# Casting FFN weights to bf16 in DRAM: later in the DeltaNet stage, four pairs of blocks at a time

### What is the reference?

```python
xn = rmsnorm(x, g_pre_mix)
(hg_q, hg_f, hg_i, hg_gate, gdn_qkv, gdn_z, gdn_a, gdn_b, mem_q, gates) = _split_in(xn @ w_in)
o_hg = hgrn2_chunked(...)                      # branch 1
qkv, conv_new = causal_conv(gdn_qkv, conv_buf, w_conv)
gq, gk, gv = jnp.split(jax.nn.silu(qkv), [GDN_QK, 2 * GDN_QK], axis=-1)
o_gdn, s_gdn_new = gdn_chunked(l2norm(gq) * GDN_DK ** -0.5, l2norm(gk), gv, beta, glog, s_gdn)
o_mem = ...                                    # branch 3, cross-attention
merged = g_hg * (o_hg @ w_br_hg) + g_gdn * (o_gdn @ w_br_gdn) + g_mem * (o_mem @ w_br_mem)
h = x + rmsnorm(merged @ w_out, g_post_mix)
gate, up = jnp.split(rmsnorm(h, g_pre_ffn) @ w_ffn_in, 2, axis=-1)    # w_ffn_in 1024 x 5632
ff = (jax.nn.silu(gate) * up) @ w_ffn_out                             # w_ffn_out 2816 x 1024
y = h + rmsnorm(ff, g_post_ffn)
```

### What does the change do?

Before, block j (from 1 on) issues the pairs 3j-3 to 3j-1, and block 8 the last one. After, block j (from 2 on) issues the pairs 4j-8 to 4j-5, and block 7 the last two. The place within a block and all else stay.

```diff
@@ pool_gdn, st_g(j)
             if j == 0:
                 for i in range(4):
                     e.dma(wz[:, 2 * i:2 * i + 2, :], w_gd[:, 3, 2 * i:2 * i + 2, :]).then_inc(*g_wz.up(i))
                 e.dma(crow[:, :, :, :], st_conv_in).then_inc(*g_crow.up("crow"))
-            for k in range(max(3 * j - 3, 0), min(3 * j, 22)):
+            for k in range(max(4 * j - 8, 0), min(4 * j - 4, 22)):
                 e.dma(w_ffn_in_h[k], w_ffn_in[k]).then_inc(*c_in.up(k))
                 e.dma(w_ffn_out_h[k], w_ffn_out[128 * k:128 * k + 128, :]).then_inc(*c_out.up(k))
```

### Where does the old version spend its time?

The page is one execution under the profiler, slowest core; times in us unless marked ns, Lnnn a source line. Parts: engine busy times, 40 slices in busy tenths (PEclk is TensorE's granted clock), DMA queues, the critical chain, the costliest instruction groups (busy, mean ns, idle before and its releaser), DMA issues.

```text
span 1667.1 us, 27902 instructions; the slowest of 8 cores (1651.8 to 1667.1 us)
## 1 busy us (share of the span) xinstructions
PE 1461.1 (88%) x11414; PEld 909.4 (55%) x11414; DVE 821.5 (49%) x1327; ACT 721.4 (43%) x1400; POOL 546.9 (33%) x582
## 2 busy tenths in 40 slices
PE   3577888888829878888889999999999999999996
PEld 2465777777617667676644444445444444444542
DVE  4566777777624777665632222237631432323421
ACT  2656666777735455666632222246311112112221
POOL 4333544545432433221213333356421212112102
PEclk9787999999969988898889999999999999999998
DMA  8472434444395534430481221024561442433311
GB/s 171 108 126 47 71 58 71 71 58 71 62 191 128 146 84 126 100 64 17 73 175 26 45 32 26 7 71 139 203 221 61 153 138 79 154 109 102 130 61 45
DMA packets 44912, 159.24 MB, mean 96 GB/s; under 512 B 6444, under 2 KB 7696, under 8 KB 43696
## 3 DMA queue, kind: packets, MB, share of 16 engines
q0 software_dynamic: 31328, 110.64, 31.7%
q1 hardware_dynamic: 13456, 46.82, 8.4%
HBM read 191.49 MB, written 36.36 MB: 137 GB/s over the span
## 4 chain that ended last, share of the span: by engine, by line
PE 70%; DVE 12%; ACT 9%; DMA 6%; issue 2%; POOL 1%; POOLq 0%; DVEq 0%; ACTq 0%; SPq 0%
PE psum L106 67%; PE psum L111 2%; ACT glnv L116 2%; ACT L116 2%; DMA wkv<-w_mem_kv 2%; DMA xt<-x_prompt 1%; DVE hS L121 1%; ACT mP L116 1%; DVE gVb L121 1%; DMA geGbc<-decay_h 1%; DVE hth L158 1%; ACT hln L116 1%; DVE gknT L121 1%; DVE gTn L138 1%; DVE gNT L121 1%
## 5 line engine op out<-in xcount | busy, mean ns | idle before, releaser
L106 PE MATMUL psum<-hnT,wfi 128*128 128x512 bf16 (+1 forms) x1760 | 315.8, 342 | 1.7 <-DVE hnT L121 0.9
L106 PEld LDWEIGHTS psum<-hnT,wfi 128*128 128x128 bf16 x1760 | 147.7, 98 | 167.9 <-DMA wfi<-w_ffn_in_h 2.6
L106 PE MATMUL psum<-xnT,wgate 128*128 128x512 bf16 (+1 forms) x960 | 190.8, 343 | 0.0
L116 ACT ACTIVATE fth<-psum 128x512 f32<-128x512 f32 x110 | 57.5, 523 | 234.0 <-PE psum L106 230.6
L116 ACT ACTIVATE mgth<-psum 128x512 f32<-128x512 f32 (+1 forms) x120 | 62.1, 522 | 196.2 <-DVE mgterm L133 116.5
L133 DVE SCALAR_TENSOR_TENSOR fs<-fth,psum 128x512 f32<-128x512 f32 x110 | 65.4, 594 | 142.3 <-ACT fth L116 141.5
L106 PEld LDWEIGHTS psum<-xnT,wgate 128*128 128x128 bf16 x960 | 82.9, 98 | 92.2 <-issue 1.8
L106 PE MATMUL psum<-wfoa,actT 128*128 128x512 bf16 (+1 forms) x578 | 130.3, 379 | 0.0
L101 POOL DMA_DIRECT2D wfi<-w_ffn_in_h x88 | 47.1, 535 | 233.3 <-PE psum L106 229.1
L133 DVE SCALAR_TENSOR_TENSOR mgterm<-mgth,psum 128x512 f32<-128x512 f32 (+1 forms) x80 | 47.5, 594 | 110.8 <-PE psum L106 94.8
L106 PE MATMUL psum<-xnT,whg 128*128 128x256 bf16 (+1 forms) x864 | 101.9, 278 | 0.0
(11 more groups left out here) (329 smaller groups left out, 2887.7 us busy)
## 6 DMA issues: line engine op xcount, KB each, us to landing
wfi<-w_ffn_in_h POOLq DMA_DIRECT2D x88, 512.0 KB, 3.7
w_ffn_in_h<-w_ffn_in POOLq DMA_DIRECT2D x22, 512.0 KB, 15.4
xt<-x_prompt SPq DMA_DIRECT2D x16, 512.0 KB, 5.7
oxt<-x_prompt SPq DMA_DIRECT2D x16, 512.0 KB, 3.7
y_prompt<-fyt SPq DMA_DIRECT2D x16, 512.0 KB, 2.6
wgate<-w_in_gates POOLq DMA_DIRECT2D x8, 768.0 KB, 6.9
w_ffn_out_h<-w_ffn_out POOLq DMA_DIRECT2D x22, 256.0 KB, 16.0
wfoa<-w_ffn_out_h POOLq DMA_DIRECT2D x17, 256.0 KB, 4.1
```

Source lines behind the costliest of these rows:

```text
L106: return self.go(self.h.matmul(out, lhsT=lhsT, rhs=rhs, start=start, stop=stop))
L116: return self.go(self.h.activation(out=out, in_=in_, func=func, **kw))
```

### How long did it take before?

| | |
|---|---|
| time, median of 3 runs | 1663.55 us (1663.01 to 1663.6) |
| span of the profiled execution (slowest core, 3) | 1667.1 us (cores: 1651.8 to 1667.1) |
| busy over the span | PE 88%, DVE 49%, ACT 43%, POOL 33% |
| chain that ended last | PE 70%, DVE 12%, ACT 9%, DMA 6% |
| loads of prompt rows `xt<-x_prompt` | x16, 512 KB, median 5.7 us to landing |
| `w_ffn_in_h<-w_ffn_in` | x22, 512 KB, median 15.4 us to landing; issue 506 ns; 97.6 to 423.0 us |
| `w_ffn_out_h<-w_ffn_out` | x22, 256 KB, median 16.0 us to landing |
| 161 to 205, 205 to 249, 249 to 294 us | PE clock 0.92; DMA engines 0.44, 0.43, 0.42 busy |
| core 1: ACT's wait for `xt`; first and last `w_ffn_in` issue | 6.9 us; 96.4 and 418.3 us |
| core 3: the same | 10.8 us; 97.6 and 423.0 us |

### What happened to the run time?

About level: a run takes 0.41% less time than it did.

The changed kernel takes 1657.79 us (median of 6 runs), the kernel before 1663.57 us beside it: 5.8 us less. The ratio is 0.9959, 95% interval 0.994 to 0.9978; that excludes 1, so the kernel is faster, by 0.4%.

A forecast was written before the change was run, and what follows sets the result against it. In the DeltaNet stage no engine is full; the chain through ACT, DVE and PE ends each block. Removing block 1's row wait gains 11 us, the fourth pair costs nothing: 1663.5 - 11 = 1652.5 us, between 1648 and 1658.

The forecast's parts named there:

- The cause: DeltaNet block 1: a prompt-row load behind three weight-transfer pairs takes 24.4 us, ACT waits 10.8 us; without them about 6 us.
- I take 11: Whole-kernel gain in us from block 1, taken between 9.8 (0.9 of core 3's wait) and at most 13.1.
- The upper bound: DeltaNet block 1 becoming as short as block 0, a gain of at most 13.1 us.
- The fourth pair: Blocks 2 to 6: two more issues of 0.5 us, absorbed by POOL's 2.4 us idle; queue work ends before the decay rows.
- the forecast 26: Queue's work per block with the fourth pair: about 26 us, up from about 19 us of 44 us.
- the last pairs: End of the weight transfers: they leave a block earlier, long before the FFN reads them.
- The strongest way to the other side: Fourth pair runs into the decay rows and their spread; five blocks lose 3 us each, giving 1667.5 us; slower had 0.04.

The follow-up runs named there:

- the small transfers: Changed kernel plus six transfers of 16 rows of 128 numbers in block 1, where the three pairs stood; ratio 0.9954, median 1658.8 us.

### Why was the prediction right in direction and its size was too large?

**The cause held.** The forecast was that one load of prompt rows, slowed by three pairs of weight transfers issued just before it, stalls ScalarE in block 1 of the DeltaNet stage, and that taking the pairs out of the block brings this back. This is the main cause of the 5.8 us. On core 3 the load took 24.4 us before and 3.7 us once the pairs were gone; ScalarE's wait in block 1 (8.3 us in the mean of the cores) vanished on all eight, and the block shrank from 60.9 to 54.1 us. With four pairs in the block the load took 28.5 us, the wait 13.3 us in the mean, and the kernel 1671.1 us (1665.6 us before on that chip). In this kernel and in the kernel before, on every core, the wait is the load's time to landing less 13.5 us, the time after which ScalarE comes for the rows. With the same number of issues in block 1 but hardly any bytes the kernel kept its gain (ratio 0.9954). So what the transfers move does it, across queues: the rows come from SyncE's queue, the weights from GpSimd's. The Trainium skill, "DMA: Bandwidth & Descriptors", "Issuing engines are not separate DMA queues", says that transfers started by SyncE or GpSimd run on the same 16 DMA engines and interleave. The trace agrees that the engines are shared: 24.4 us against 3.7 us for the same 512 KB on a queue that carried only such loads then, with a mean busy share of 1.09 over the 18 us from 98 us on.

**The size was wrong.** "I take 11" was 9.8 us from the wait of core 3 (10.8 us times 0.9), raised towards the difference between block 1 and block 0 (13.1 us). The term was too large because one core stood for all: core 3 had the longest wait and the longest block 1 of the eight. It did gain 10.2 us in this block, near the forecast, but the mean core gained 60.9 - 54.1 = 6.8 us, and this is about what the kernel gained (5.8 us on one chip; 7.3 us on another with the small transfers in, where the mean core gained 6.3 us). The waits of the other cores were in the trace. That the time still fell inside the range, 0.2 us from its end, owes as much to the width of the range as to the forecast. That core 3 was the slowest of the execution came from elsewhere too: its HGRN and memory stage took 401.4 us, where core 1's took 390.0; after the change core 3's took 392.2 us, another core was slowest, and nothing in the change touches that.

**The upper bound was not reached.** Block 1 as short as block 0 was set as the most. Without any wait for rows it took 53 to 56 us, against 50. Part of this goes with TensorE's granted clock. Before, block 1 less its wait was 52.4 or 52.5 us on seven of the eight cores. After, it took 52.9 to 53.1 us on four cores, whose clock over the block was 0.90, 54.3 us on two at 0.84 and 56.0 us on two at 0.82. The windows of block 1 after the change, core 3 and core 0 (columns as in the windows above):

```profile
93.06:146.10 53.04, 39.88 (x422) 33.54 (x420) 40.90 (x63) 40.05 (x76) 14.83 (x13) 0.90 0.18 55
93.47:149.48 56.01, 43.64 (x428) 36.42 (x427) 40.99 (x63) 40.21 (x76) 14.81 (x13) 0.82 0.18 53
```

VectorE, ScalarE and GpSimd are busy equally long in both; only TensorE needs 3.8 us more. So the whole wait of 8.3 us went, and 1.5 us of it was lost again in the mean, because block 1 now runs longer than the old block less its wait. Why these cores were granted less clock, and the 3 us that even the fast ones stand above block 0, is not shown.

**The fourth pair cost nothing, as forecast.** Blocks 2 to 6 took 44.5 us in the mean of the cores with three pairs and with four, and the decay rows left 35.3 and 35.4 us after the mask. On core 3 GpSimd's next square of the conv output came 9.3 us after the mask in both; its wait before it shrank from 2.4 to 1.5 us by the issues of the fourth pair. The DMA engines' busy share over a block rose from 0.43 to 0.56, 24.6 of 44 us, near the forecast 26. Three pairs a block from block 2 on, with the last four pairs cut, took 1657.3 and 1658.1 us, the same as four pairs.

**What the forecast did not see** is why the batch of four is needed. It counted the batch as a cost alone and said of the last pairs only that they leave a block earlier. With the delay but three pairs a block, four pairs remained for the last block; there a 384 KB store of SyncE's queue landed after 22.7 instead of 2.3 us, ScalarE waited 18.4 us for its place, and the kernel took 1678.8 us, 13 us more than the kernel before on the same chip. With those four pairs cut it took 7 us less than the kernel before, so they cost 20 us. The batch moves the bytes out of block 1 and still ends them before that store. The strongest way to the other side was thus real in kind, a small transfer caught behind the bulk, but its place was the end of the stage and not the decay rows.

### What carries over to other kernels?

- Bulk transfers that nobody waits for still cost: look at what else is in flight behind them, on every queue, and put them where no small transfer with a waiting reader follows within the time that they fill the engines. Here blocks 2 to 6 take four pairs each for nothing, while three pairs in block 1 cost 7 us and four in block 8 cost 20 us.
- A wait made this way has a threshold: one pair ahead of the load was free, three cost a mean wait of 8.3 us, four 13.3 us. It can be read from the trace: the time from the load's issue to when its reader would come, here 13.5 us, is what the load may take. Deferring work shifts the tail as well, so follow the last pieces to where they land.
- Take the size of a gain from all cores. The page shows the slowest core, and its wait may be the longest: 10.8 us here, against a mean of 8.3 us and a shortest of 4.2 us.

### What did the runs show of the hardware?

- A load of 512 KB on a queue of its own landed after 17.7 to 24.4 us over the eight cores beside three pairs of casting transfers (by the share of a later block, 0.44 x 44.3 us, about 19 us of the engines' time), after 25.0 to 28.5 us beside four, after 5.0 to 6.2 us behind one, and after 3.7 us alone on core 3. With half of the engines' time, twice its time alone, it would have landed in about 7 us, an estimate; it landed far later, and the runs do not show how the engines divide their turns.
- The HGRN and memory stage, with the same instructions on every core, took 389.5 to 401.6 us in the executions profiled, and the longer ones tend to have the lower granted clock (correlation -0.7 over 64 cores). The windows view of that stage in the kernel before, core 3, then core 1 (the column before the last two is the clock, 0.84 and 0.87 of full speed):

```profile
449.00:851.00 402.00, 316.62 (x3358) 244.75 (x3359) 238.30 (x402) 227.42 (x429) 108.39 (x128) 0.84 0.51 108
```

```profile
445.00:835.00 390.00, 306.39 (x3350) 237.82 (x3348) 239.71 (x402) 226.88 (x427) 109.34 (x127) 0.87 0.52 111
```

- The clock also fell in the stall itself: PE's granted clock was 0.66 in the 11 us in which ScalarE waited, and 0.84 in the same stretch after the change. TensorE had stood idle 4.6 us before it went on at 117.3 us, and from 118 to 122 us its clock was 0.50, the lower of its two levels (1.2 of 2.4 GHz).
